# Shift and scale columns by products on the w_mod blocks, four x buffers, later store waits, and ScalarE statistics in the tail

**Profile.** One profiled execution on the slowest core, in us unless ns is written; L12 is line 12 of the kernel. 1 busy time (PEld: TensorE's weight loads), 2 busy tenths in 40 slices (PEclk: granted clock), 3 DMA queues, 4 the chain that ended last, 5 costly groups with the idle time before them and its releaser, 6 DMA issues. The chain is left out here.

```text
span 1731.6 us, 32559 instructions
## 1 busy us (share of the span) xinstructions
PE 1496.0 (86%) x13616; PEld 1179.0 (68%) x13617; DVE 926.9 (54%) x1076; ACT 624.5 (36%) x911; POOL 224.4 (13%) x177
## 2 busy tenths in 40 slices
PE   2699799979699999898999979944999999999960
PEld 1584444434399999776888868844888888888850
DVE  5446425375644444464332237845669557675817
ACT  1201022132122222342221123323768568685820
POOL 0006201010100000023100000000323223232310
PEclk9999899989899999999999989955999999999985
DMA  9544310200200000212111032335679777797625
GB/s 349 208 148 133 152 43 29 80 25 12 76 14 4 4 4 5 77 60 103 55 55 37 19 135 107 143 129 170 223 269 365 244 248 252 240 381 230 205 58 209
DMA packets 84302, 229.39 MB, mean 132 GB/s; under 512 B 5584, under 2 KB 16464, under 8 KB 81120
## 3 DMA queue, kind: packets, MB, share of 16 engines
q1 hardware_dynamic: 72672, 188.10, 29.7%
q0 software_dynamic: 7520, 27.33, 6.8%
q10 hardware_dynamic: 4000, 12.32, 2.0%
HBM read 194.18 MB, written 33.55 MB: 132 GB/s over the span
## 5 line engine op out<-in xcount | busy, mean ns | idle before, releaser
L560 PE MATMUL ps<-hT,ring 128*128 128x512 f32 x448 | 197.0, 599 | 10.3 <-PEq L131 10.3
L560 PEld LDWEIGHTS ps<-hT,ring 128*128 128x128 f32 x448 | 85.6, 192 | 120.4 <-issue 120.4
L1204 PE MATMUL ps<-hT_hi,g_hi 128*128 128x512 f32 x256 | 101.3, 396 | 0.5 <-DVE hT_lo L1164 0.5
L1204 PE MATMUL ps<-hT_lo,g_hi 128*128 128x512 f32 x256 | 99.6, 389 | 0.0
L1204 PE MATMUL ps<-hT_hi,g_lo 128*128 128x512 f32 x256 | 99.6, 389 | 0.0
L1754 DVE TENSOR_TENSOR wg_lo<-wg,wg_hi 128x2048 fp32r<-128x2048 f32 x32 | 73.5, 2301 | 8.7 <-DMA gate1b<-gate_scratch 4.4
L1714 ACT ACTIVATE xT<-ps,modc 128x128 f32<-128x128 f32 x208 | 75.6, 478 | 4.5 <-PE ps L1813 4.5
L1688 POOL DMA_INDIRECT acc_scratch<-yst,to x25 | 59.1, 2366 | 122.2 <-DVE yst L1780 122.2
L1754 DVE TENSOR_TENSOR wu_lo<-wu,wu_hi 128x2048 fp32r<-128x2048 f32 x32 | 71.7, 2283 | 0.6 <-ACT wu_hi L1725 0.6
L1754 DVE TENSOR_TENSOR wd_lo<-wd,wd_hi 128x2048 fp32r<-128x2048 f32 x32 | 71.8, 2285 | 0.0
L670 DVE TENSOR_TENSOR dz<-zraw 128x1024 f32<-128x1024 f32 x14 | 17.2, 1226 | 101.6 <-ACT zraw L604 101.5
(11 more groups left out here) (345 smaller groups left out, 3666.0 us busy)
## 6 DMA issues: line engine op xcount, KB each, us to landing
wg<-e_gate_dram SPq DMA_DIRECT2D x16, 2048.0 KB, 10.2
wu<-e_up_dram SPq DMA_DIRECT2D x16, 2048.0 KB, 10.5
wd<-e_down_dram SPq DMA_DIRECT2D x16, 2048.0 KB
mod_w<-w_mod_dram SPq DMA_DIRECT2D x24, 1024.0 KB, 5.3
ring<-w_in_dram SPq DMA_DIRECT2D x10, 1024.0 KB, 6.6
ring<-w_in_dram SPq DMA_DIRECT2D x16, 512.0 KB, 3.7
kt<-x_dram ACTq DMA_DIRECT2D x8, 512.0 KB, 6.3
ring<-w_out_dram SPq DMA_DIRECT2D x8, 512.0 KB, 5.9
```

The costliest lines, as they stand in the source:

```text
L560: ins = pe.matmul(bank(m % 4), ring[:, n // 2 % 3, n % 2, kc, :], hT[:, kc, h * 512:(h + 1) * 512], start=(kc == 0), stop=(kc == KC - 1))
L1204: ins = pe.matmul(bank(b + h), w[i][:, kc, :], x[o][:, kc, H[h]], start=(kc == 0 and m == 0), stop=(kc == chunks - 1 and m == 2))
```

**Starting point.**

- median of 3 runs: 1736.3 us
- profiled execution, its own time: 1733.32 us
- its span: 1731.6 us
- TensorE (PE) busy: 1496.0 us, 86%
- VectorE (DVE) busy: 926.9 us, 54%
- ScalarE (ACT) busy: 624.5 us, 36%
- GpSimd (POOL) busy: 224.4 us, 13%
- mean DMA rate: 132 GB/s

**Computes.**

```python
def _ln(x, eps=LN_EPS):
    mu = jnp.mean(xf, -1, keepdims=True)
    var = jnp.mean(jnp.square(xf - mu), -1, keepdims=True)
    return (xf - mu) * lax.rsqrt(var + eps)

cond = jax.nn.silu(c)                                  # 1024
mod = (cond @ w_mod[i] + b_mod[i])[:, None, :]         # w_mod: 1024 x 6144
shift1, scale1, gate1, shift2, scale2, gate2 = jnp.split(mod, 6, axis=-1)
h = (_ln(x) * (1 + scale1) + shift1)
z = h @ w_in[i]
...                                                    # mixer, experts
x = layer_norm(DEEPNORM_ALPHA * x + (1 + gate2) * ffn, ln2_g[i], ln2_b[i])
```

**Modification.** It does four things. (1) TensorE makes the shift1 and scale1 columns itself: behind the transposes of block i it multiplies w_mod block i, as the stationary operand, by a column of `cond`, 16 one-column products, and adds them up in PSUM over the eight blocks. VectorE no longer works on these eight blocks. (2) x has four buffers in place of two. (3) The waits for the stores of yb and of the gate move from the end of the first stage into the next one, ahead of what overwrites their source. (4) In the last stage the statistics of blocks 1 to 7 are made on ScalarE, as a sum and a sum of squares with the accumulator output.

```diff
@@ first stage, loads
-                if n >= 3:
-                    sp.wait_ge(mod_acc, n - 2)
+                if 3 <= n < KC + 3:
+                    sp.wait_ge(mod_cols, min(n - 2, KC))
+                if n >= KC + 3:
+                    sp.wait_ge(mod_acc, n - 2 - KC)
...
-            for i in range(2):
-                sp.wait_ge(yb_out[i], 32)
-            sp.wait_ge(gate2_out, 16)
...
-                if i >= 2:
-                    act.wait_ge(x_norm, i - 1)
-                act.dma_start(xs[:, i % 2, :], a["x"][i * P:(i + 1) * P, :]).then_inc(x_in[i % 2], 16)
-            load_x(0)
-            load_x(1)
+                if i >= 4:
+                    act.wait_ge(x_norm, i - 3)
+                act.dma_start(xs[i % 4], a["x"][i * P:(i + 1) * P, :]).then_inc(x_in[i % 4], 16)
+            for i in range(4):
+                load_x(i)
@@ first stage, VectorE
-            dve.wait_ge(cond_ready, 1)
             for i in range(NT):
...
-                mod_row(i)
+            dve.wait_ge(cond_ready, 1)
             dve.wait_ge(mod_mm, 1)
@@ first stage, TensorE
+            def columns_of_first(kc):
+                pe.wait_ge(cond_ready, 1)
+                pe.wait_ge(mod_slot[kc % 3], 16 * (kc // 3 + 1))
+                for c in range(2 * KC):
+                    ins = pe.matmul(ps[:, 4, c:c + 1], mod_w[:, kc % 3, c * P:(c + 1) * P], cond[:, kc:kc + 1], start=(kc == 0 and c == 0), stop=(kc == KC - 1 and c == 2 * KC - 1))
+                ins.then_inc(mod_cols, 1)
+                if kc == KC - 1:
+                    pe.wait_ge(mod_cols, KC)
+                    pe.sem_inc(mod_mm, 1)
...
                 ins.then_inc(x_turned, 1)
+                columns_of_first(i)
...
-            pe.wait_ge(mod_acc, KC)
-            mod_columns(0, 0, 4, 0)
-            mod_columns(0, D, 4, KC).then_inc(mod_mm, 1)
@@ second stage
                 act.wait_ge(S["p_a_mm"], p + 1)
+                if p < 2:
+                    act.wait_ge(sem(f"yb_out{p}"), 32)
...
+                if p == 0:
+                    dve.wait_ge(sem("gate2_out"), 16)
@@ last stage, ScalarE
+            def total(i):
+                act.wait_ge(acc_in[i], 16)
+                if i >= 2:
+                    act.wait_ge(S["sum"], i - 1)
+                act.activation(unused[:, 0, :], acc[:, i, :], ACT.Identity, accum_out=mv[:, i, 0:1]).then_inc(S["sum"], 1)
+            def squares(i):
+                act.wait_ge(S["minus"], i)
+                if i >= 2:
+                    act.wait_ge(S["square"], i - 1)
+                act.activation(unused[:, 1, :], acc[:, i, :], ACT.Square, bias=mv[:, i, 0:1], accum_out=mv[:, i, 1:2]).then_inc(S["square"], 1)
+            total(1)
+            root(0)
+            for i in range(2, NT + 2):
+                if i < NT:
+                    total(i)
+                if i <= NT:
+                    squares(i - 1)
+                if i >= 3:
+                    root(i - 2)
@@ last stage, VectorE
+            def minus_mean(i):
+                dve.wait_ge(S["sum"], i)
+                dve.tensor_scalar(mv[:, i, 0:1], mv[:, i, 0:1], -1.0 / D, None, ALU.mult).then_inc(S["minus"], 1)
+            def variance(i):
+                dve.wait_ge(S["square"], i)
+                dve.tensor_scalar(mv[:, i, 1:2], mv[:, i, 1:2], 1.0 / D, LN_EPS, ALU.mult, ALU.add).then_inc(S["stat"], 1)
...
-                    ins = dve.bn_stats(st[:, i, h, :], x[:, h * 512:(h + 1) * 512])
-                link(ins)
-                link(dve.bn_aggr(mv[:, i, :], st[:, i].rearrange("p a b -> p (a b)")))
-                dve.tensor_scalar(mv[:, i, 1:2], mv[:, i, 1:2], LN_EPS, None, ALU.add).then_inc(S["stat"], 1)
-                link(dve.scalar_tensor_tensor(out=x, in0=x, scalar=mv[:, i, 0:1], in1=rows[:, 0, :], op0=ALU.subtract, op1=ALU.mult))
+                if i:
+                    dve.wait_ge(S["minus"], i)
+                    dve.wait_ge(S["square"], i)
+                link(dve.scalar_tensor_tensor(out=x, in0=x, scalar=mv[:, i, 0:1], in1=rows[:, 0, :], op0=ALU.add, op1=ALU.mult))
+                if i + 2 < NT:
+                    minus_mean(i + 2)
+                if i + 1 < NT:
+                    variance(i + 1)
```

More of the change, by code:

```diff
@@ L180, in build @@
                     project_and_gate(tiles(s), env, yb_d, gate2_d)
-                    phase_ends(keep=["p_w_slot0", "p_w_slot1"])
+                    phase_ends(keep=["p_w_slot0", "p_w_slot1", "yb_out0", "yb_out1", "gate2_out"])
                 with ExitStack() as s:
@@ L221, in project_and_gate @@
     rt, at, bt, kt, vt = (env[n] for n in ("rt", "at", "bt", "kt", "vt"))
-    xs, xn = kt[:, 0:2, :], kt[:, 2:4, :]
+    xs, xn = [kt[:, 0, :], kt[:, 1, :], at[:, 2, :], at[:, 3, :]], kt[:, 2:4, :]
     gateb, gate2b = vt[:, 0, :], vt[:, 1, :]
@@ L225, in project_and_gate @@
     u, yb = at, bt[:, 0:2, :]
-    macc = [x.rearrange("p a t -> p (a t)") for x in (at[:, 2:4, :], kt[:, 0:2, :], bt[:, 2:4, :])]
+    macc = {j: x.rearrange("p a t -> p (a t)") for j, x in ((1, kt[:, 0:2, :]), (2, bt[:, 2:4, :]))}
     stats = sb("stats", [P, NT, 2, 6])
@@ L238, in project_and_gate @@
     bsb = sb("bsb", [P, NP, P])
-    consts_in, x_in, x_norm, x_turned = sem("consts_in"), [sem("x_in0"), sem("x_in1")], sem("x_norm"), sem("x_turned")
+    consts_in, x_in, x_norm, x_turned = sem("consts_in"), [sem(f"x_in{i}") for i in range(4)], sem("x_norm"), sem("x_turned")
     x_stats, x_rstd, h_evac, h_ready = sem("x_stats"), sem("x_rstd"), sem("h_evac"), sem("h_ready")
@@ L244, in project_and_gate @@
     cond_ready, mod_acc, mod_mm, mod_ready = sem("cond_ready"), sem("mod_acc"), sem("mod_mm"), sem("mod_ready")
+    mod_cols = sem("mod_cols")
     v_mm, v_gelu, v_var, v_rstd, v_norm, v_scaled = (sem(n) for n in ("v_mm", "v_gelu", "v_var", "v_rstd", "v_norm", "v_scaled"))
@@ L270, in _ @@
                 load_mod(n)
-            sp.wait_ge(x_in[(NT - 1) % 2], 16 * (NT // 2))
+            sp.wait_ge(x_in[(NT - 1) % 4], 16 * (NT // 4))
             for n, g in enumerate((Z_V, Z_V + 2, Z_U, Z_U + 2)):
@@ L306, in _ @@
                 act.activation(mv[:, i, 1:2], mv[:, i, 1:2], ACT.Sqrt).then_inc(x_rstd, 1)
-                if i + 2 < NT:
-                    load_x(i + 2)
+                if 4 <= i + 3 < NT:
+                    load_x(i + 3)
                 if i >= 1:
@@ L352, in mod_row @@
                 else:
-                    dve.wait_ge(mod_acc, n)
+                    dve.wait_ge(mod_acc, n - KC)
                     dve.scalar_tensor_tensor(out=macc[j], in0=mod_w[:, n % 3, :], scalar=cond[:, kc:kc + 1], in1=macc[j],
@@ L359, in mod_column @@
                                                 in1=env["cols"][:, COLS[name][0]:COLS[name][0] + KC], op0=ALU.add, op1=ALU.add)
-            dve.wait_ge(cond_ready, 1)
             for i in range(NT):
-                dve.wait_ge(x_in[i % 2], 16 * (i // 2 + 1))
+                dve.wait_ge(x_in[i % 4], 16 * (i // 4 + 1))
                 for h in range(2):
-                    ins = dve.bn_stats(stats[:, i, h, :], xs[:, i % 2, h * 512:(h + 1) * 512])
+                    ins = dve.bn_stats(stats[:, i, h, :], xs[i % 4][:, h * 512:(h + 1) * 512])
                 link(ins)
@@ L372, in _ @@
                     dve.wait_ge(x_turned, i - 1)
-                dve.tensor_scalar(xn[:, i % 2, :], xs[:, i % 2, :], mv[:, i, 0:1], mv[:, i, 1:2], ALU.subtract, ALU.mult).then_inc(x_norm, 1)
-                mod_row(i)
+                dve.tensor_scalar(xn[:, i % 2, :], xs[i % 4], mv[:, i, 0:1], mv[:, i, 1:2], ALU.subtract, ALU.mult).then_inc(x_norm, 1)
+            dve.wait_ge(cond_ready, 1)
             dve.wait_ge(mod_mm, 1)
@@ L494, in _ @@
                     ins.then_inc(u_mm, 1)
-            pe.wait_ge(mod_acc, 3 * KC)
+            pe.wait_ge(mod_acc, 2 * KC)
             pe.wait_ge(u_gelu, 2 * NP)
@@ L1870, in combine @@
     rows = sb("rows3", [P, 2, D])
-    st = sb("st3", [P, NT, 2, 6])
+    st = sb("st3", [P, 2, 6])
     mv = sb("mv3", [P, NT, 2])
-    names = "rows_in stat sd chain fin stored".split()
+    unused = sb("unused", [P, 2, D])
+    names = "rows_in sum minus square stat sd chain fin stored".split()
     S = {n: sem("f_" + n) for n in names}
@@ L1891, in _, with root @@
                 act.dma_start(acc[:, i, :], acc_d[i * P:(i + 1) * P, :]).then_inc(acc_in[i], 16)
-            for i in range(NT):
+            def total(i):
[8 more added lines that the diff above has]
+                act.activation(unused[:, 1, :], acc[:, i, :], ACT.Square, bias=mv[:, i, 0:1], accum_out=mv[:, i, 1:2]).then_inc(S["square"], 1)
+            def root(i):
                 act.wait_ge(S["stat"], i + 1)
                 act.activation(mv[:, i, 1:2], mv[:, i, 1:2], ACT.Sqrt).then_inc(S["sd"], 1)
+            total(1)
[7 more added lines that the diff above has]
+                    root(i - 2)
         @block.vector
@@ L1903, in link @@
                 dve.wait_ge(S["chain"], chain[0])
+            def minus_mean(i):
[4 more added lines that the diff above has]
```

(20 more changed lines are left out.)

**Forecast.** The prediction took TensorE, at 9.0 us a block, to bound the changed head. From 1736.3 us it added 19.5 for the head and took off 3 for the store waits and 8 for the tail: 1745 us, range 1728 to 1751.

**After the run.** The kernel now needs 0.58% more time.

The changed kernel took 1745.2 us, the median of 7 runs (1739.68 to 1747.92), against 1735.3 us for the kernel before in its 7 runs (1730.89 to 1739.01). The ratio is 1.0058 with a 95% interval of 1.0038 to 1.0078: slower by 0.6%, about 10 us. The span of the profiled executions went from 1731.6 to 1740.7 us, by 9.1.

The account below looks back on a forecast made before the run.

Parts of the forecast that it names:

- The rate of the products: In the head, the one-column products stay slow on TensorE, at 0.218 us a pass as in the kernel before.
- The forecast's way to a faster kernel: In the head, products at 0.12 us a pass, about 5 us a block, time about 1716; faster given 0.19.
- The length of the head: TensorE needs 9.0 us a block, 72 for eight, ending near 86; the head grows by 19 to 20 us.
- the transposes' 1.97 and the products' 7.0 us: TensorE's two costs per block in the head, added one behind the other to 9.0 us.
- the one or two microseconds set aside for a late first w_mod block: At the head's start, one or two us more for the first w_mod block behind four x loads.
- The store waits: Between gate store and next stage's TensorE start, 206.12 to 210.89, moving the waits on saves about 3 us.
- The tail: In the last stage, the period falls from 4.34 to about 3.15 us; seven periods give about 8 us.
- one table for all: In the last stage, ScalarE's sum and square, about 1.0 us each, fit beside VectorE's loop given a single table.
- The sum: Whole kernel: 1736.3 + 19.5 - 3 - 8 = 1745 us; slower given 0.75.

**Why the prediction was right, and which of its terms were mis-sized.**

**The main cause.** The change makes the 16 one-column products that give shift1 and scale1 once for each of eight w_mod blocks instead of once in all, on TensorE between the transposes. With them TensorE alone sets the length of the stage's head: it was busy 67.54 of the 67.55 us from 12.44 to 79.99. With this part alone undone (the columns made once, from VectorE's sums) the kernel took 1724.03 us instead of 1745.2, and the v projection began at 65.79 us instead of 85.15. So this part costs 20 us, and the three other parts together gain about 10; the kernel is 10 us slower. With half of the products left out the period of a block fell from 8.42 to 5.01 us, just the 3.41 us of the 16 passes left out.

**The rate of the products, right.** The forecast took 0.218 us a pass from the kernel before and expected that the new products would stay at that rate. They took 6.83 us for 32 passes, 0.213 each, for all eight blocks, with TensorE busy 20.00 of the 20 us from 20 to 40 and from 40 to 60. The cause, which the forecast left unnamed, is the array's clock at its low level. The granted clock's column can't show this, as it reads 1.00 in the whole head; the times of the passes do. With the products widened to 128 equal columns, the same w_mod weights passed at 0.117 us (3.74 over 32), the transposes fell from 1.95 to 1.04 us, and the kernel fell to 1725.04 us. And the one-column form itself took 0.115 us a pass (1.84 over 16) at the end of the changed kernel's first stage, where the granted clock read 1.00 behind dense work. In the kernel with 128 columns the granted clock fell to 0.50 (1.2 GHz) around 3.94 us of idleness; the transposes then took 1.97 us again, and the next 32 passes, during which it rose, took 5.39.

The Trainium skill, in "TensorE: Matmul & The Clock Gate", section "Part 1: The HAM clock gate", says that "the default state is throttled, and activity releases the throttle". The traces agree for idleness and for wide products (3.94 us idle, and 5.39 down to 3.74 us). TensorE busy without a break with one-column products and short transposes kept the low rate from 12 to 80 us, so here its busy time did not tell its clock. The forecast's way to a faster kernel was passes at 0.12 us, and a time of about 1716. The 128-column form had such passes and took 1725.04 us. Its head was 6.7 us shorter than before and not 10, since it waited 3.94 us for a late x block and made that block's and the first block's products at the low clock; and the last stage gave less than forecast, as told below.

**The length of the head, mis-sized.** Forecast was 9.0 us a block and a head longer by 19 to 20 us; it became 8.42 us a block and 13.8 us. Two terms failed. The forecast added the transposes' 1.97 and the products' 7.0 us. But the products took 6.83, and the two groups overlap in the trace: the products start at 22.60 while the transposes run until 22.81, and the next transposes at 29.29 while the products run until 29.43. Together this saves 0.54 us a block, over 4 us in eight. The products' weight loads start still earlier, at 22.39. The Trainium skill's same page, section "Step-by-step: what each phase is for", says that weight loads are pulled ahead of running matmuls; the trace agrees by 22.39 against 22.81. And the one or two microseconds set aside for a late first w_mod block were not needed: the first products began at 14.17 us, straight behind the transposes.

Some of the difference came back later in the first stage, in the profiled execution: the gate store was issued 16.64 us later than before, not 13.8. The first v block took 9.80 us against 8.77, and in the one-column and the small position-mixing products at the stage's end the granted clock fell to 0.50 where it had been full before. This is not a fixed cost of the change. A kernel with the same first stage, in which only VectorE's order in the last stage differs, kept the full clock there, and from the start of the v projection to the second stage it took 136.31 us, against 139.47 in the changed kernel and 139.54 before.

**The store waits, right.** The waits for the stores of yb and of the gate moved on into the next stage. Forecast was a gain of 3 us; from the gate store's issue to the first product of the next stage it is 1.86 us instead of 4.77, a gain of 2.9. In the profiled executions of all the kernels with moved waits it is 1.86 to 1.88 us. This is read from traces; the part was not run alone.

**The tail, mis-sized.** In the last stage ScalarE makes the statistics of blocks 1 to 7. Forecast was a gain of 8 us from a period falling from 4.34 to 3.15. The period fell further, to 2.84, which gained 9.1 us between the first products of block 1 and block 7. But block 1's first product came 4.2 us later into the stage; the end added 0.3. The stage gained 4.6 us.

The step that the forecast left out is this start: VectorE can't finish block 0 before the variance step of block 1, and this waits for a chain on ScalarE that begins when block 1 has landed, 11.35 us into the stage (sum of block 1, table load, root of block 0, sum of block 2, squares of block 1). With block 1's load issued directly behind block 0's on the same queue the sum began 8.24 us into the stage, the stage was 3.0 us shorter and the kernel took 1741.67 us. With only the negated mean of block 1 moved behind VectorE's first product nothing was gained (1744.85 us). There was one table for all, as the forecast asked, but its load of 1.28 us now stands in that chain, behind the sum (1711.87), where before it ran at 1689.00, ahead of the first block's landing. That this is the better part of the 1.1 us that are left was not run.

**The sum.** The forecast put the head's loss too high, by 5 to 6 us, and the tail's gain too high, by 3.4 us; these have opposite signs, and 2.8 us of the head's part came back by the end of the first stage. So the sum came out at 1745 for a measured 1745.2; as a difference it was 8.5 us for a measured 9.9. The level was right partly by luck; the direction was right by its mechanism. The x buffers, which the forecast priced at nothing beside a TensorE-bound head, could bring nothing in the changed kernel by its trace, where VectorE finished its last block 21 us ahead of the products' end; no run leaves them out. With the columns back on VectorE the head was 5.56 us shorter than before.

**What to carry to other kernels.**

Before work is moved to an engine that looks idle, count its passes at the rate that the same form has in that very stage. At the full clock a one-column pass cost TensorE as much as one of 128 columns (0.115 and 0.117 us), and a head made of one-column products stayed at the low clock, the transposes between them too. The same sums as 4 products of 512 columns took 4.55 us a block, transposes included, instead of 8.42 and made the kernel 1722.78 us. When an engine's statistics are handed to another engine, look at when that engine's first input lands and what stands in its queue behind it.

**What the runs showed of the hardware that was not expected.**

- More work was faster. With 128 moving columns in place of one, 32 passes over the same weights took 3.74 us in place of 6.83, and the transposes between them 1.04 in place of 1.95.
- The granted clock's column reads 1.00 from the first transposes to at least 43 us in every kernel here, also while passes run at half rate. In the kernel with 512-column products it reads 1.00 both before and after the transposes went from 1.94 to 1.09 us. Later in the same execution, once a change is on record, it reads 0.50 where passes are slow. Until the first such change, then, the time of a pass is the better witness. That the column lacks the state at the start is how I read this, and no run here tests it.
- A stream of one-column products can also be where the clock falls, with TensorE busy all the time. At the end of the changed kernel's first stage, 16 such passes took 1.84 us and the next 16 took 2.41. It does not happen in every execution: in the kernel that differs only in the order of the last stage they took 1.84 and 1.93 us, at a granted clock of 1.00 throughout. The windows (columns as before) show the fall:

```profile
205.00:206.00 1.00, 1.00 (x11) 1.00 (x11) 0.00 (x0) 0.00 (x0) 0.00 (x0) 1.00 0.00 0
206.00:207.50 1.50, 1.50 (x11) 1.50 (x10) 0.00 (x0) 0.00 (x0) 0.00 (x0) 0.66 0.00 0
207.50:212.00 4.50, 4.50 (x43) 4.49 (x45) 3.18 (x5) 0.00 (x0) 0.00 (x0) 0.50 0.00 0
```
